# Requesting each expert matrix of a mixture-of-experts layer in two halves with a signal each

## The chip, the core and the metric

The kernel runs on one core of a Trainium2 chip. The metric is the device time of one execution in microseconds (us). Its engines are TensorE (PE in the profile, its weight loads PEld), VectorE (DVE), ScalarE (ACT), GpSimd (POOL) and SyncE (SP); the core's 16 DMA engines move data between device memory (HBM) and on-chip memory.

## What is computed

One decoder layer on 256 tokens of width 2048, in float32: two token mixers side by side (HGRN2 and a block attention), a mixture of experts, and a gated per-layer embedding with a last norm. The part that matters here is the mixture. Each token picks one of 4 groups and 2 of that group's 8 experts, so there are 32 experts. The reference, cut to the expert itself:

```python
def expert_block(args):
    xr, e = args
    return (jax.nn.silu(xr @ w_gate[e]) * (xr @ w_up[e])) @ w_down[e]
# w_gate, w_up: (32, 2048, 512); w_down: (32, 512, 2048); float32, 4 MB each
```

The results are weighted and added into the tokens they belong to.

## The kernel before

**Stages.** A dense stage streams 60 blocks of weights (`halves`, 2 MB each) through a ring of three buffers. Then come the experts, in passes of one expert and at most 32 of its tokens; with these inputs there are 32 passes, one for each expert. At the end a short dense stage (called PLE, 8 more blocks of 2 MB) and the last norm.

**One pass** (function `expert`, on PE). `half_hidden(acc[0], w_g)` multiplies the window of 32 tokens (`win`) with the gate matrix: 16 products, one for each chunk `k` of 128 rows of the contraction over 2048, which the profile shows as 32 records on line 1449. Then `combine` spreads the rows of the pass before over the tokens (line 1477, 16 records). `half_hidden(acc[1], w_u)` does the same with the up matrix. Small work follows: weights and the next window are turned (lines 1464, 1434, 1442), the hidden values are folded (line 1456). At last 16 products with the down matrix (line 1508, 32 records). DVE adds what `combine` left in PSUM (line 1113); ACT and DVE copy the rows of down out (lines 631 and 1105).

**Buffers.** Five slots hold one 4 MB matrix each (128 partitions of 32 KB). In the loop, from the third pass on, gate always goes to `slot_e` (the profile calls it `arena`), up to `slot_b` and down to `slot_a`: one buffer for each kind of matrix.

**Order on SP.** SP issues all the big transfers on one queue, in program order. In the loop it waits for `gate_done` of the pass whose gate matrix is used up and requests the next gate matrix (line 302), waits for `up_done` and requests up (line 305), waits for `down_done` and requests down (line 308). After the loop it requests three PLE blocks (line 362) without a wait. On PE, `expert` waits for each matrix's landing once, ahead of its first product:

```python
pe.wait_ge(gate_in, landed_at[0])
half_hidden(acc[0], w_g).then_inc(gate_done, 1)
```

The matrices lie in HBM as (expert, partition, 8192 floats), so that each partition's share of a matrix is one run of 32 KB.

Of the kernel before, what the change touches and what calls it, by code (L numbers as in the profile page):

```python
# [14 lines left out]
P = 128  # L15
# [3 lines left out]
DC = D // P  # L19
HEADS = 8  # L20
HW = HEADS * P
EXPERTS, GROUPS = 32, 4
# [10 lines left out]
HALF = 4096  # L33
# [77 lines left out]
def build_layer(nc, x, pt, halves, ple_proj, learned, router, consts, masks, w_gate, w_up, w_down, g_final, out):  # L111
    with ExitStack() as ctx:
# [3 lines left out]
        def sem(name):  # L116
            return ctx.enter_context(nc.semaphore(name))
# [103 lines left out]
        acc = [ctx.enter_context(nc.psum_tensor(f"acc{b}", [P, 512], F32)) for b in range(2)]  # L221
# [3 lines left out]

        raw_in = [sem(f"raw_in{n}") for n in range(RING)]
        ple_in = [sem(f"ple_in{n}") for n in range(RING)]
        a_in, b_in, c_in, d_in, e_in = [sem(f"slot_{n}_in") for n in "abcde"]
        gate_done, up_done, down_done = sem("gate_done"), sem("up_done"), sem("down_done")
        x_in = [sem(f"x_in{c}") for c in range(4)]  # L230
        first_in = [sem(f"first_in{q}") for q in range(PER_HALF - 1)]
# [49 lines left out]
        def _(sp):  # L281
# [15 lines left out]
            def one(e):  # L297

                return slice(e, e + 1) if isinstance(e, int) else bass.ds(e, 1)

            def load_gate(e, slot, landed_in):
                sp.dma_start(slot, w_gate[one(e)].rearrange("e p f -> (e p) f")).then_inc(landed_in, 16)

            def load_up(e, slot, landed_in):
                sp.dma_start(slot, w_up[one(e)].rearrange("e p f -> (e p) f")).then_inc(landed_in, 16)

            def load_down(e, slot, landed_in):
                sp.dma_start(slot, w_down[one(e)].rearrange("e p f -> (e p) f")).then_inc(landed_in, 16)

            for h in range(DENSE_HALVES):  # L310
                if h >= RING:
                    sp.wait_ge(lo_ready, PER_HALF * (h - RING + 1))
                if h:
                    load_dense(h, h % RING)
                if h == 0:
                    sp.dma_start(work[:, 0:7 * P], masks).then_inc(masks_in, 16)
                if h == FIRST_OUT // PER_HALF + 3:

                    sp.wait_ge(s["om_done"], 1)
                    sp.dma_start(wr, router).then_inc(s["router_in"], 16)  # L320
                    sp.wait_ge(bite_used, FIRST_OUT)
                    sp.wait_ge(s["sum_ready"], 8)
                    load_up(0, slot_e, e_in)
                if h == FIRST_OUT // PER_HALF + 5:
                    sp.wait_ge(s["merged_turned"], 4)
                    load_gate(0, slot_d, d_in)
                if h == (AT_ATT[1] + 20) // PER_HALF + 2:

                    sp.wait_ge(s["pT_ready"], 2)
                    for t in range(TT):  # L330
                        sp.dma_start(x_t[t], xv[t]).then_inc(s["x_again"], 16)

            sp.wait_ge(lo_ready, PER_HALF * (DENSE_HALVES - 1))
            load_down(0, slot_a, a_in)
            sp.wait_ge(bite_used, DENSE)
            load_gate(1, slot_b, b_in)
            load_up(1, slot_c, c_in)
            sp.wait_ge(gate_done, 1)
            load_down(1, slot_d, d_in)
            sp.wait_ge(up_done, 1)  # L340
            load_gate(2, slot_e, e_in)
            sp.wait_ge(up_done, 2)
            sp.dma_start(proj_sb, ple_proj).then_inc(s["proj_in"], 16)
            sp.dma_start(p_T, pt).then_inc(s["proj_in"], 16)
            load_up(2, slot_b, b_in)
            load_down(2, slot_a, a_in)
            sp.wait_ge(s["tab_ready"], 1)
            passes = sp.value_load(tab[0:1, PASSES:PASSES + 1], min_val=EXPERTS, max_val=MAX_PASSES)

            with sp.Fori(3, passes) as n:  # L350
                e = sp.value_load(tab[0:1, bass.ds(n, 1)], min_val=0, max_val=EXPERTS - 1)
# [829 lines left out]
        def _(pe):  # L1181
# [184 lines left out]
            for block in range(N_IN + N_UP + N_OUT):  # L1366
# [10 lines left out]
                for i in range(bites):  # L1377
# [5 lines left out]
                    for half in range(2):  # L1383
# [3 lines left out]
                        for n in range(2):  # L1387
                            k = 2 * i + n
# [40 lines left out]
            def dispatch(n):  # L1429

                pe.wait_ge(s["cols_ready"], n + 1)
                for t in range(TT):
                    for q in range(TILES):
                        ins = mm(mid[WIN * q:WIN * (q + 1), 512:1024], sel[:, t, :], x_t[t][:, 512 * q:512 * (q + 1)],  # L1434
                                 start=t == 0, stop=t == 1)
                ins.then_inc(s["xw_ready"], 1)

            def turn_window(n):

                pe.wait_ge(s["xw_out"], n + 1)  # L1440
                for b in range(4):
                    ins = nc.tensor.transpose(acc[0][:, P * b:P * (b + 1)], xw[:, P * b:P * (b + 1)], ident)
                ins.then_inc(s["winT_ready"], 1)

            def half_hidden(bank, w):

                for k in range(DC):
                    rows = slice(WIN * (k % TILES), WIN * (k % TILES + 1))
                    ins = mm(bank[rows, :], win[:, k, :], w[:, FE * k:FE * (k + 1)], start=k < TILES, stop=k >= DC - TILES)  # L1449
                return ins  # L1450

            def folded(k):

                into = (mid[:, 0:FC * WIN], acc[1][:, 0:FC * WIN])[k]
                for c in range(FC):
                    ins = mm(into[:, WIN * c:WIN * (c + 1)], gu_sb[:, FE * k + P * c:FE * k + P * (c + 1)], fold,
                             start=True, stop=True)
                ins.then_inc(s["folded"], 1)

            def turn_weights(m):  # L1460

                pe.wait_ge(s["pair_ready"], m + 1)
                for t in range(TT):
                    ins = nc.tensor.transpose(mid[:, P * t:P * (t + 1)], sel_pair[:, t, :], ident)
                ins.then_inc(s["selT_ready"], 1)

            def combine(m, v):

                if v == 0:
                    pe.wait_ge(s["selT_out"], m + 1)  # L1470
                    pe.wait_ge(s["rows_act"], m * 2 + 2)
                if v == 2:
                    pe.wait_ge(s["rows_dve"], m * 2 + 2)
                if v >= 4:
                    pe.wait_ge(s["added"], m * 8 + (COUNTED + v - 3))
                n, t = v // 2, v % 2
                mm(big[:, 512 * (v % 4):512 * (v % 4 + 1)], sel_T[:, t, :], y_sb[:, 512 * n:512 * (n + 1)],  # L1477
                   start=True, stop=True).then_inc(s["filled"], 1)

            def expert(m, slots, landed_at, begin=False):  # L1480

                (gate_in, w_g), (up_in, w_u), (down_in, w_d) = slots
                pe.wait_ge(s["win_ready"], m + 1)
                pe.wait_ge(gate_in, landed_at[0])
                half_hidden(acc[0], w_g).then_inc(gate_done, 1)
                if not begin:
                    for v in range(8):
                        combine(m + (-1), v)
                pe.wait_ge(up_in, landed_at[1])
                if not begin:  # L1490
                    pe.wait_ge(s["hid_ready"], m)
                half_hidden(acc[1], w_u).then_inc(up_done, 1)
                turn_weights(m)
                dispatch(m + 1)
                pe.wait_ge(s["selT_out"], m + 1)
                pe.wait_ge(s["gu_out"], m * 2 + 1)
                folded(0)
                turn_window(m + 1)
                pe.wait_ge(s["gu_out"], m * 2 + 2)
                folded(1)  # L1500
                pe.wait_ge(down_in, landed_at[2])
                pe.wait_ge(s["hid_ready"], m + 1)
                if not begin:
                    pe.wait_ge(s["added"], m * 8 + (COUNTED + -8))
                for n in range(4):
                    for c in range(FC):
                        rows = slice(WIN * c, WIN * (c + 1))
                        ins = mm(big[rows, 512 * n:512 * (n + 1)], hid[:, c, :],  # L1508
                                 w_d[:, D * c + 512 * n:D * c + 512 * (n + 1)], start=True, stop=True)
                ins.then_inc(down_done, 1)  # L1510
# [10 lines left out]
            dispatch(0)  # L1521
            turn_window(0)
            expert(0, ((d_in, slot_d), (e_in, slot_e), (a_in, slot_a)), (16, 16, 16), True)
            expert(1, ((b_in, slot_b), (c_in, slot_c), (d_in, slot_d)), (16, 16, 32))
            pe.wait_ge(s["proj_in"], 32)
            pe.wait_ge(s["rows_act"], 4)
# [12 lines left out]
            for b in range(N_PLE * IN_BITES):  # L1539
# [4 lines left out]
                for t in range(TT):  # L1544
                    for n in range(2):
                        k = k2 + n
# [70 lines left out]
```

## Time and profile before

| | us |
|---|---|
| device time, median of 3 runs (lowest, highest) | 1796.99 (1796.84, 1797.42) |
| the profiled execution: device time | 1796.21 |
| the profiled execution: span from first to last instruction | 1794.4 |
| PE busy in the span | 1630.7 (91%) |
| mean share of the DMA queue q1 over 16 engines | 75.0% |

All times in rows are counted from the span's start. The device time of the profiled execution is 1.8 us more than its span, and 0.8 us below the median of the three runs.

### The profile page before, as it was taken

The page shows a single profiled execution, that of the slowest core. Times are in us where ns is not written, and L with a number is a line of the kernel's source. Part 1 is how long each engine was busy: PE and PEld are TensorE (multiplying, and loading weights), DVE is VectorE, ACT ScalarE, POOL GpSimd, SP SyncE. Part 2 cuts the span into 40 slices and gives each one's busy share as a digit, 9 for nine tenths or more (in the row PEclk, how much of TensorE's full clock was granted, in tenths as well). Part 3 has the DMA queues.
Part 4 walks back from the last instruction along what each step waited for, and adds up shares of the span by engine and source line. Part 5 has one row for each costly group of instructions (what it writes and reads, how often), then busy time and mean ns, then how long its engine had stood idle before and what let it go on. Part 6 is the DMA issues. An engine that isn't in the chain of part 4 may idle for free.

```text
span 1794.4 us, 21452 instructions
## 1 busy us (share of the span) xinstructions
PE 1630.7 (91%) x8810; PEld 992.4 (55%) x8810; DVE 790.4 (44%) x1130; ACT 522.8 (29%) x747; POOL 7.6 (0%) x6
## 2 busy tenths in 40 slices
PE   7999999999999999899897889888888888887997
PEld 6888888888888888633332333232323333333585
DVE  4456666555554665442332323233333323232564
ACT  6543334445544444321111111111111010111364
POOL 0000000000010000000000000000000000000000
PEclk9999999999999999899998989898899889998999
DMA  8453444454455566589999999999999999999751
GB/s 313 178 187 141 150 179 166 163 188 165 164 222 201 188 252 271 234 342 377 432 432 432 432 432 431 432 432 432 431 432 432 432 431 432 432 430 432 316 200 49
DMA packets 26910, 556.92 MB, mean 310 GB/s; under 512 B 3056, under 2 KB 3184, under 8 KB 5232
## 3 DMA queue, kind: packets, MB, share of 16 engines
q1 hardware_dynamic: 26864, 556.25, 75.0%
q8 instruction: 35, 0.57, 0.1%
q14 instruction: 11, 0.09, 0.0%
HBM read 554.14 MB, written 2.10 MB: 310 GB/s over the span
## 4 chain that ended last, share of the span: by engine, by line
PE 57%; DMA 38%; ACT 2%; DVE 1%; issue 1%; SPq 0%; DVEq 0%; ACTq 0%
DMA arena<-in_w_gate 37%; PE acc L1261 12%; PE acc L1263 12%; PE acc L1262 12%; PE acc L1449 9%; PE big L1261 2%; PE big L1263 2%; PE big L1309 2%; PE big L1262 2%; PE big L1477 1%; PE big L1508 1%; DMA ring<-in_halves 1%; PE big L1517 1%; PE mid L1434 1%; ACT bite_hi L431 1%
## 5 line engine op out<-in xcount | busy, mean ns | idle before, releaser
L757 DVE TENSOR_TENSOR bite_lo<-ring,bite_hi 128x1024 fp32r<-128x1024 f32 x240 | 295.0, 1245 | 220.9 <-ACT bite_hi L431 220.2
L431 ACT ACTIVATE bite_hi<-ring 128x1024 fp32r<-128x1024 f32 x240 | 253.5, 1060 | 297.0 <-PE acc L1263 288.6
L1261 PE MATMUL acc<-bite_hi,hT_hi 128*128 128x512 f32 x832 | 328.9, 395 | 6.8 <-ACT work L474 3.3
L1263 PE MATMUL acc<-bite_lo,hT_hi 128*128 128x512 f32 x832 | 324.7, 390 | 0.0
L1262 PE MATMUL acc<-bite_hi,hT_lo 128*128 128x512 f32 x832 | 324.6, 390 | 0.0
L1113 DVE TENSOR_TENSOR y_all<-y_all,big 128x512 f32<-128x512 f32 x248 | 170.4, 688 | 263.0 <-PE big L1477 263.0
L1449 PE MATMUL acc<-arena,small 128*32 128x512 f32 x1024 | 150.8, 744 | 107.4 <-DMA arena<-in_w_gate 104.8
L1477 PE MATMUL big<-work,small 128*128 128x512 f32 x512 | 228.6, 599 | 1.2 <-ACT work L631 1.2
L1261 PEld LDWEIGHTS acc<-bite_hi,hT_hi 128*128 128x128 f32 x832 | 156.9, 189 | 41.5 <-DVE bite_lo L757 9.6
L1263 PEld LDWEIGHTS acc<-bite_lo,hT_hi 128*128 128x128 f32 x832 | 156.6, 188 | 33.0
L1262 PEld LDWEIGHTS acc<-bite_hi,hT_lo 128*128 128x128 f32 x832 | 156.9, 189 | 31.2
L1477 PEld LDWEIGHTS big<-work,small 128*128 128x128 f32 x512 | 94.5, 190 | 134.7 <-issue 132.6
L1508 PE MATMUL big<-slot_a,small 128*32 128x512 f32 x992 | 143.3, 730 | 19.6 <-DVE small L1099 10.8
L1449 PEld LDWEIGHTS acc<-arena,small 128*32 128x32 f32 x1024 | 36.4, 132 | 220.5 <-DMA arena<-in_w_gate 130.2
L1449 PE MATMUL acc<-slot_b,small 128*32 128x512 f32 x992 | 112.9, 595 | 0.0
L1105 DVE COPY work<-big 128x512 f32<-128x512 f32 x64 | 41.2, 686 | 158.6 <-PE big L1508 158.6
L614 ACT ACTIVATE small<-acc 128x512 f32<-128x512 f32 x32 | 19.1, 598 | 313.9 <-PE acc L1449 313.9
L631 ACT ACTIVATE work<-big 128x512 f32<-128x512 f32 x64 | 34.7, 595 | 199.0 <-PE big L1508 199.0
L1508 PEld LDWEIGHTS big<-slot_a,small 128*32 128x32 f32 x992 | 36.5, 129 | 101.7 <-issue 101.7
L609 ACT ACTIVATE small<-acc 128x512 f32<-128x512 f32 x32 | 19.1, 597 | 225.9 <-PE acc L1449 225.9
L1449 PEld LDWEIGHTS acc<-slot_b,small 128*32 128x32 f32 x992 | 29.4, 109 | 78.8 <-issue 78.0
L1434 PE MATMUL mid<-xtok,small 128*32 128x512 f32 x528 | 65.0, 611 | 1.6 <-DVE small L1025 1.6
(253 smaller groups left out, 1383.9 us busy)
## 6 DMA issues: line engine op xcount, KB each, us to landing
arena<-in_w_gate SPq DMA_DIRECT2D x31, 4096.0 KB, 23.6
slot_a<-in_w_down SPq DMA_DIRECT2D x31, 4096.0 KB, 23.6
slot_b<-in_w_up SPq DMA_DIRECT2D x30, 4096.0 KB, 22.8
ring<-in_halves SPq DMA_DIRECT2D x59, 2048.0 KB, 7.8
hT_all<-in_halves SPq DMA_DIRECT2D x6, 2048.0 KB, 8.5
arena<-in_w_up SPq DMA_DIRECT2D x1, 4096.0 KB, 18.5
slot_b<-in_w_gate SPq DMA_DIRECT2D x1, 4096.0 KB, 12.3
hT_all<-in_w_up SPq DMA_DIRECT2D x1, 4096.0 KB, 21.7
```

The lines of the kernel that those rows point to most:

```text
L431: nc.scalar.activation(bite_hi[:, BITE * buf:BITE * (buf + 1)], src, ACT.Copy).then_inc(hi_ready, 1)
L757: tt(bite_lo[:, at], ring[g // PER_HALF % RING][:, quarter:quarter + BITE], bite_hi[:, at].bitcast(F32), ALU.subtract).then_inc(lo_ready, 1)
L1105: nc.vector.tensor_copy(y_sb[:, 512 * k:512 * (k + 1)], big[:, 512 * k:512 * (k + 1)])\
L1113: tt(ys, x_t[v % 2][:, w] if first else ys, big[:, 512 * (v % 4):512 * (v % 4 + 1)], ALU.add)\
L1261: mm(dst, x_hi, y_hi, start=start, stop=False)
L1262: mm(dst, x_lo, y_hi, start=False, stop=False)
L1263: return mm(dst, x_hi, y_lo, start=False, stop=stop)
L1309: ins = mm(big[:, P * m:P * (m + 1)], k_h[:, h, P * b:P * (b + 1)], q_h[:, h, P * b:P * (b + 1)], start=True, stop=True)
L1434: ins = mm(mid[WIN * q:WIN * (q + 1), 512:1024], sel[:, t, :], x_t[t][:, 512 * q:512 * (q + 1)], start=t == 0, stop=t == 1)
L1449: ins = mm(bank[rows, :], win[:, k, :], w[:, FE * k:FE * (k + 1)], start=k < TILES, stop=k >= DC - TILES)
L1477: mm(big[:, 512 * (v % 4):512 * (v % 4 + 1)], sel_T[:, t, :], y_sb[:, 512 * n:512 * (n + 1)], start=True, stop=True).then_inc(s["filled"], 1)
L1508: ins = mm(big[rows, 512 * n:512 * (n + 1)], hid[:, c, :], w_d[:, D * c + 512 * n:D * c + 512 * (n + 1)], start=True, stop=True)
```

## The change

Every expert matrix is requested by two DMAs of 2 MB in place of one of 4 MB: chunks 0 to 7 of its 16 (for down: rows 0 to 255 of the 512 of its contraction), then the others. Each slot has two semaphores, one for each half. In HBM each matrix is laid out as two blocks, so that a partition's share of a half is one run of 16 KB. On PE gate and up wait for the first half ahead of product 0 and for the second ahead of product 8; down waits for both halves ahead of its first product. SP requests both halves of a matrix together, behind the one wait that stood there before. Lines of the changed kernel are 1 to 8 higher than before.

```diff
-        a_in, b_in, c_in, d_in, e_in = [sem(f"slot_{n}_in") for n in "abcde"]
+        a_in, b_in, c_in, d_in, e_in = [[sem(f"slot_{n}{half}_in") for half in range(2)] for n in "abcde"]
...
             def load_gate(e, slot, landed_in):
-                sp.dma_start(slot, w_gate[one(e)].rearrange("e p f -> (e p) f")).then_inc(landed_in, 16)
+                for half in range(2):
+                    sp.dma_start(slot[:, HALF * half:HALF * (half + 1)],
+                                 w_gate[half][one(e)].rearrange("e p f -> (e p) f")).then_inc(landed_in[half], 16)
...
-            def half_hidden(bank, w):
+            def half_hidden(bank, w, landed_in, landed_at):
 
                 for k in range(DC):
+                    if k % (DC // 2) == 0:
+                        pe.wait_ge(landed_in[k // (DC // 2)], landed_at)
                     rows = slice(WIN * (k % TILES), WIN * (k % TILES + 1))
...
-                pe.wait_ge(gate_in, landed_at[0])
-                half_hidden(acc[0], w_g).then_inc(gate_done, 1)
+                half_hidden(acc[0], w_g, gate_in, landed_at[0]).then_inc(gate_done, 1)
...
-                pe.wait_ge(up_in, landed_at[1])
                 if not begin:
                     pe.wait_ge(s["hid_ready"], m)
-                half_hidden(acc[1], w_u).then_inc(up_done, 1)
+                half_hidden(acc[1], w_u, up_in, landed_at[1]).then_inc(up_done, 1)
...
-                pe.wait_ge(down_in, landed_at[2])
+                for half in range(2):
+                    pe.wait_ge(down_in[half], landed_at[2])
...
-    rows = lambda w, n: a(w[0]).reshape(EXPERTS, n, P, -1).transpose(0, 2, 1, 3).reshape(EXPERTS, P, -1)
+    rows = lambda w, n: a(w[0]).reshape(EXPERTS, 2, n // 2, P, -1).transpose(1, 0, 3, 2, 4).reshape(2, EXPERTS, P, -1)
```

`load_up` and `load_down` change as `load_gate` does.

SP's instructions in the loop over the experts before, with what each waits for in brackets (the first ISA row works out the address of the expert):

```order
L302 ISA [waits gate_done]
L302 DMA arena<-in_w_gate 128x8192
L305 DMA slot_b<-in_w_up 128x8192 [waits up_done]
L308 DMA slot_a<-in_w_down 128x8192 [waits down_done]
L350 REGISTER_ALU
L350 COMPARE_AND_BRANCH
```

and in the changed kernel:

```order
L303 ISA [waits gate_done]
L303 DMA arena<-in_w_gate 128x4096
L303 ISA
L303 DMA arena<-in_w_gate 128x4096
L308 DMA slot_b<-in_w_up 128x4096 [waits up_done]
L308 DMA slot_b<-in_w_up 128x4096
L313 DMA slot_a<-in_w_down 128x4096 [waits down_done]
L313 DMA slot_a<-in_w_down 128x4096
```

Six transfers of half the size stand where three stood, in the same order and behind the same three waits.

PE's instructions at the head of a pass in the loop before, from the gate products to the first of `combine`:

```order
L1484 REGISTER_ALU [waits win_ready]
L1449 MATMUL acc<-arena,small 32x512 [waits slot_e_in]
L1449 MATMUL acc<-arena,small 32x512 x15
L1471 ISA [waits selT_out]
L1477 MATMUL big<-work,small 128x512 [waits rows_act]
```

and in the changed kernel:

```order
L1455 REGISTER_ALU [waits win_ready]
L1457 MATMUL acc<-arena,small 32x512 [waits slot_e0_in]
L1457 MATMUL acc<-arena,small 32x512 x7
L1457 MATMUL acc<-arena,small 32x512 [waits slot_e1_in]
L1457 MATMUL acc<-arena,small 32x512 x7
L1479 ISA [waits selT_out]
```

The one wait ahead of 16 products has become a wait ahead of the first 8 and a wait ahead of the last 8; nothing has changed its place otherwise.

## Rows read from the trace of the kernel before

**Rows 1.** The page, part 2: the span in 40 slices of 44.9 us.

```profile
PE   7999999999999999899897889888888888887997
DMA  8453444454455566589999999999999999999751
GB/s 313 178 187 141 150 179 166 163 188 165 164 222 201 188 252 271 234 342 377 432 432 432 432 432 431 432 432 432 431 432 432 432 431 432 432 430 432 316 200 49
```

**Rows 2.** The page, part 4: the chain that ended last.

```profile
PE 57%; DMA 38%; ACT 2%; DVE 1%; issue 1%; SPq 0%; DVEq 0%; ACTq 0%
```

**Rows 3.** Chain in order of time, head and tail of the loop: start, us, what.

```profile
847.41 20.54 DMA arena<-in_w_gate
...
1629.84 25.25 DMA arena<-in_w_gate
1655.09 0.04 issue
1655.14 6.21 PE acc L1449 x32
1661.34 7.06 PE big L1477 x16
```

**Rows 4.** Who waited for whom, PE, 868 to 1656: total us, times, longest.

```profile
PE acc L1449 <- DMA arena<-in_w_gate: 104.8, 28, 6.0
```

**Rows 5.** SP's DMA issues, timeline of 820 to 870: start, us, instruction.

```profile
824.63 0.35 SPq L302 DMA_DIRECT2D arena<-in_w_gate  x1
835.12 0.34 SPq L305 DMA_DIRECT2D slot_b<-in_w_up  x1
843.83 0.33 SPq L308 DMA_DIRECT2D slot_a<-in_w_down  x1
847.41 0.34 SPq L302 DMA_DIRECT2D arena<-in_w_gate  x1
```

**Rows 6.** The DMA view of 1000 to 1500: packets, then queue q1's share of 16 engines.

```profile
DMA packets 7421, 215.91 MB, mean 432 GB/s; under 512 B 832, under 2 KB 832, under 8 KB 832
...
q1 hardware_dynamic: 7421, 215.91, 100.3%
```

**Rows 7.** The DMA view of 1674.2 to 1686.4, where only 2 MB blocks move.

```profile
DMA packets 352, 5.24 MB, mean 430 GB/s; under 512 B 32, under 2 KB 32, under 8 KB 32
...
q1 hardware_dynamic: 352, 5.24, 100.9%
```

**Rows 8.** SP's DMA issues, timeline of 1600 to 1700.

```profile
1640.33 0.33 SPq L305 DMA_DIRECT2D slot_b<-in_w_up  x1
1649.19 0.33 SPq L308 DMA_DIRECT2D slot_a<-in_w_down  x1
1649.74 0.81 SPq L362 DMA_DIRECT2D hT_all<-in_halves  x2
1650.60 0.43 SPq L362 DMA_DIRECT2D arena<-in_halves  x1
```

**Rows 9.** Issues of 1649 to 1652: count, KB each, median us from issue to landing.

```profile
slot_a<-in_w_down SPq DMA_DIRECT2D x1, 4096.0 KB, 25.3
hT_all<-in_halves SPq DMA_DIRECT2D x2, 2048.0 KB, 31.9
arena<-in_halves SPq DMA_DIRECT2D x1, 2048.0 KB, 38.6
```

**Rows 10.** PE's timeline of the last two passes, idle time and its releaser in brackets.

```profile
1625.99 3.64 PE L1449 MATMUL acc<-arena,small 128*32 128x512 f32 x32 [1.76 <-DMA arena<-in_w_gate]
...
1645.50 3.64 PE L1508 MATMUL big<-slot_a,small 128*32 128x512 f32 x32 [0.72 <-DMA slot_a<-in_w_down]
1655.14 6.21 PE L1449 MATMUL acc<-arena,small 128*32 128x512 f32 x32 [6.00 <-DMA arena<-in_w_gate]
...
1677.07 5.34 PE L1508 MATMUL big<-slot_a,small 128*32 128x512 f32 x32 [0.57 <-DVE small L1099]
```

**Rows 11.** Stretches: us; busy PE, PEld, DVE, ACT, POOL; PEclk, DMA share, GB/s.

```profile
1626.00:1629.50 3.50, 3.50 (x32) 0.92 (x32) 0.65 (x3) 0.00 (x0) 0.00 (x0) 1.00 0.96 412
...
1655.20:1660.20 5.00, 5.00 (x24) 1.12 (x28) 0.00 (x0) 0.00 (x0) 0.00 (x0) 0.50 1.02 439
...
1677.50:1680.50 3.00, 3.00 (x20) 0.90 (x16) 0.00 (x0) 0.00 (x0) 0.00 (x0) 0.50 1.01 431
```

More of the change, by code:

```diff
@@ L301, in load_gate @@
             def load_gate(e, slot, landed_in):
-                sp.dma_start(slot, w_gate[one(e)].rearrange("e p f -> (e p) f")).then_inc(landed_in, 16)
+                for half in range(2):
+                    sp.dma_start(slot[:, HALF * half:HALF * (half + 1)],
+                                 w_gate[half][one(e)].rearrange("e p f -> (e p) f")).then_inc(landed_in[half], 16)
             def load_up(e, slot, landed_in):
-                sp.dma_start(slot, w_up[one(e)].rearrange("e p f -> (e p) f")).then_inc(landed_in, 16)
+                for half in range(2):
+                    sp.dma_start(slot[:, HALF * half:HALF * (half + 1)],
+                                 w_up[half][one(e)].rearrange("e p f -> (e p) f")).then_inc(landed_in[half], 16)
             def load_down(e, slot, landed_in):
-                sp.dma_start(slot, w_down[one(e)].rearrange("e p f -> (e p) f")).then_inc(landed_in, 16)
+                for half in range(2):
+                    sp.dma_start(slot[:, HALF * half:HALF * (half + 1)],
+                                 w_down[half][one(e)].rearrange("e p f -> (e p) f")).then_inc(landed_in[half], 16)
             for h in range(DENSE_HALVES):
@@ L1500, in expert @@
                 folded(1)
-                pe.wait_ge(down_in, landed_at[2])
+                for half in range(2):
+                    pe.wait_ge(down_in[half], landed_at[2])
                 pe.wait_ge(s["hid_ready"], m + 1)
```

## The prediction, made before the changed kernel was run

> **What bounds the kernel now.** I read the slices first [rows 1]. From the twentieth slice to the thirty-seventh the DMA engines are full and move 430 to 432 GB/s in every slice: this is the loop over the experts, some 800 of the 1794 us. The chain of work [rows 2] gives DMA 38% of the span, and in order of time [rows 3] it names one transfer again and again: from 847.41 on it is always the gate matrix that ends PE's wait. The waits say the same [rows 4]: 28 times PE waits for gate, 104.8 us in all, never over 6.0 us at a time. So in the loop PE has time to spare, and it gathers in front of gate.
>
> A reader could take those 104.8 us for the prize: if gate may begin with its first half, one 2 MB transfer earlier, the wait shrinks. The question is what a shorter wait frees. Gate lands at 847.41 + 20.54 = 867.95 and for the last expert at 1629.84 + 25.25 = 1655.09 [rows 3]. Between these stand 27 passes of three matrices, 81 loads in 787.14 us: **9.718 us for a load** of 4,194,304 bytes, which is 432 GB/s, the rate of the slices. The landings thus follow each other at the full rate of the 16 engines, whatever PE does. When PE gives a slot back earlier, SP's request only stands in the queue longer: the last down matrix is issued at 1649.19 and lands 25.3 us later [rows 8, 9], behind one and a half others. An earlier gate_done changes no landing while the queue never runs dry.
>
> So the loop is bound by bytes over rate, and the change can act in three places: the rate, the edge before the queue is full, and what PE does after the last gate has landed.
>
> **Term 1, the rate.** Bytes are the same, but they move in runs of 16 KB per partition rather than 32 KB, with twice the completion signals. In 1000 to 1500 there are 7421 packets, 832 of them the tiny ones of the signals, so 6589 of 32 KB, at 100.3% of 16 engines over 500 us: 1.003 x 8000 / 6589 = 1.218 us for one packet [rows 6]. The same queue moves 16 KB packets at full load right behind the last down matrix, in the PLE blocks: 352 - 32 = 320 packets at 100.9% over 12.2 us, 1.009 x 195.2 / 320 = 0.6155 us, twice which is 1.231 [rows 7]. That is 13 ns more for each 32 KB, and with 8 such packets per engine in a matrix 0.106 us more for a load: my upper end. But a share above 100% says that the records overlap a little, and more so for the small packets; divided by its share a packet takes 1.2142 and 0.6100 us, and the difference is 6 ns, 0.05 us for a load: my lower end. A third reading, without packets: the last down matrix lands at 1649.19 + 25.3 = 1674.5, the third PLE block at 1650.60 + 38.6 = 1689.2 [rows 8, 9]. Three blocks in 14.7 us are 4.90 us each, two of them 9.80, against 9.718 for one of 4 MB: 0.08 us more. It lies between the ends and measures landings, which is what PE waits for, so I take 0.08.
>
> How many loads count? From the edge on: SP issues gate at 824.63, up at 835.12, down at 843.83, gate at 847.41 [rows 5]. The gaps of 10.5 and 8.7 us are still PE's doing, and about one load long; from up at 835.12 on the queue stays filled. So up, down and gate, and then the 81: 84 loads, **+6.7 us** (+4.2 by 0.05, +8.9 by 0.106). I exclude a gain in this term, since the engines are already at 100%.
>
> **Term 2, the edge.** Up to 847 PE leads, with each request put off until PE has finished with a slot. There the change adds three waits on PE to a pass (the second halves), which are fulfilled long before. They cost nothing to about 0.04 us each (the "issue" piece ahead of a gate, 1655.09, is 0.04 [rows 3]); for three passes 0 to 0.4. SP issues each matrix with two instructions of 0.33 us instead of one [rows 5]. In the loop this lies beside a queue that still holds more than one load, and ahead of the first half nothing is added. I take +0.1 for both. In the loop PE's waits are hidden by its idle time in front of gate; that cover is 104.8 / 28 = 3.7 us of a pass [rows 4] and the waits are 0.12.
>
> **Term 3, the last pass.** Here the early start pays. After the last gate has landed PE works without a pause up to the end of the layer, so what it can do before that landing is gained, once. Gate runs from 1655.14 for 6.21 us after 6.00 us of idle time, at granted clock 0.50, the lower of the two levels (1.2 of 2.4 GHz); one pass earlier, after 1.76 us idle, it took 3.64 at 1.00 [rows 10, 11]. With halves the first half lands some 4.9 us ahead, at about 1650.2, and PE has been free since 1649.1 (1645.50 + 3.64). After the landing 8 products remain, 1.8 to 3.1 us (half of 3.64 and of 6.21). PE is then 3.1 to 4.4 us earlier. But the next thing is late at once: down. Its products start at 1677.07, 21.93 after gate's start, held by PE's own work; in the pass before, they started 1645.50 - 1625.99 = 19.51 after gate's start and waited for the down matrix itself [rows 10]. With term 1 in two loads that becomes 19.7. So the gain is cut at 21.93 - 19.7 = **-2.2 us**. A further gain is possible if down then runs at the upper clock (3.64 in place of 5.34, another -1.7); but the low stretch around 1677.5 [rows 11] came behind a thin stretch of PE, and an extra wait ahead of down makes it no thicker, so I take none. At the other end, if PE is held to the lower clock for longer, some of it is lost: -1. The range of the term is -3.9 to -1.
>
> **Sum.** 6.7 + 0.1 - 2.2 = +4.6 us. On the profiled execution's 1796.21 that is 1800.8; the median stands 0.8 higher, so 1796.99 + 4.6 = **1801.6 us**, 0.26% slower. By the ends: 4.2 - 3.9 = +0.3 and 8.9 + 0.4 - 1 = +8.3. One can tell from no change about 0.2% of this kernel, 3.6 us.
>
> **Rivals.**
>
> *The packets cost nothing.* If 16 KB packets run as fast as 32 KB ones, as they nearly would if all of the excess were a matter of records, terms 2 and 3 are left: 1796.99 + 0.1 - 2.2 = 1794.9, and with a remnant of 0.02 us a load (+1.7) 1796.6. For it: the engines show 430 and 432 GB/s, hardly apart. Against it: all three readings have the same sign. This rival ends on the other side, no change; the point from which it decides is a price of (3.6 + 2.2 - 0.1) / 84 = 0.068 us a load. Below that the time is within 0.2%. Chance 0.25, with the lower end of my own term 1 in it.
>
> The Trainium skill speaks for this rival, against my term 1: in "DMA: Bandwidth & Descriptors", section "Rules for kernel authors", it asks for 128 partitions and at least 1 MiB per DMA for full bandwidth, which a 2 MB half meets as well as 4 MB does. By that rule the time would be that of this rival.
>
> *Each request has a fixed cost in the queue.* If a DMA had a start or an end in which its engines stand still, 84 more of them would show in full: one microsecond each would give 1881. Rows 6 speak against it, with 100.3% of the engines' time taken by packets across 51 loads, and rows 9, where three blocks land 4.9 us apart. Chance under 0.01.
>
> The same page's section "Anatomy of one DMA" tells of about 2 us fixed per DMA, most of it the wait for the last write's receipt. The trace agrees only for a single transfer; in the full queue here it is hidden.
>
> *The halves don't land apart.* If the engines served both requests of a matrix at once, the first half would land with the second, PE would start no earlier and term 3 would go: 1796.99 + 6.8 = 1803.8. Against it: the loads of one queue land in the order of issue (25.3, 31.9, 38.6 us [rows 9]). Chance 0.06.
>
> *The last pass gives all it can, at no price for packets.* PE stays at the upper clock and saves 3.9 us: 1793.1, faster by 0.22%. It needs two unlikely ends together. Chance 0.05.
>
> **How the numbers follow.** My forecast 0.64, free packets 0.25, halves together 0.06, the full tail 0.05. Slower by over 0.2%: my forecast but for the share of its own range that lies under +3.6 (I put 0.04 there), and the third rival: 0.66. Within 0.2%: 0.25 + 0.04 = 0.29. Faster: 0.05. For the range I leave out about one in ten on each side: 1797.0 below, in the middle of the free packets, and 1804.8 above, past the halves that land together and the upper end of term 1 in part.
>
> **What would show each step.** (1) In the loop gate's landings stand 29.39 us apart rather than 29.15, the packets of 16 KB take 0.615 us each, the rate reads 428 to 430 GB/s. (2) PE's idle time ahead of gate splits in two, each piece about 3 us, with 16 records of line 1457 before the second; the landings don't move for it. (3) In the last pass down waits for its matrix, 19.7 us after the gate's second half. (4) Up to 824 nothing has moved by over 0.5 us. The prediction is wrong if the landings in the loop still stand at 29.15, or if the queue is ever found empty there, since then an early gate_done would count.

## The result, and the profile after

The changed kernel takes 1802.96 us (median of 7 runs, 1800.21 to 1803.58), the kernel before 1796.84 in the same comparison (7 runs, 1792.35 to 1797.42). The ratio is 1.0035, 95% interval 1.0024 to 1.0047: slower by 0.35%, some 6.3 us by the ratio (the two medians lie 6.1 apart), where 4.6 had been forecast. The profiled execution took 1803.58 us with a span of 1801.8; the one before had 1796.21 and 1794.4.

The page's slices, part 2, and the chain, part 4, of the changed kernel answer to [rows 1, 2]:

```profile
DMA  8453444454455566688999999999999999999751
GB/s 310 179 187 140 155 172 175 153 187 178 154 229 187 187 273 247 254 346 355 429 429 429 428 429 428 428 429 429 428 429 428 429 428 428 429 429 428 331 201 51
...
PE 56%; DMA 39%; ACT 2%; SPq 1%; issue 1%; DVE 1%; DVEq 0%; ACTq 0%
DMA arena<-in_w_gate 32%; PE acc L1267 12%; PE acc L1269 11%; PE acc L1268 11%; DMA slot_a<-in_w_down 7%; PE acc L1457 5%; PE big L1515 3%; PE big L1485 2%; PE big L1267 2%; PE big L1268 2%; PE big L1315 2%; PE big L1269 2%; DMA ring<-in_halves 1%; PE big L1524 1%; PE mid L1440 1%
```

The engines are as full as before, but move 428 to 429 GB/s where they moved 430 to 432. In the chain the down matrix (`slot_a`) has appeared beside gate: PE now waits for it too. The DMA view of 1000 to 1500 answers to [rows 6]:

```profile
DMA packets 14715, 214.26 MB, mean 429 GB/s; under 512 B 1638, under 2 KB 1638, under 8 KB 1638
...
q1 hardware_dynamic: 14715, 214.26, 100.7%
```

14715 - 1638 = 13077 packets of 16 KB, 1.007 x 8000 / 13077 = 0.616 us each, twice which is 1.232 against 1.218 before. Who waited for whom on PE, 868 to 1662 (total us, times, longest), answers to [rows 4]:

```profile
PE acc L1457 <- DMA arena<-in_w_gate: 86.0, 43, 3.0
PE big L1515 <- DMA slot_a<-in_w_down: 38.2, 23, 2.7
PE big L1515 <- DVE small L1105: 2.3, 4, 0.6
```

In the kernel before, the same view of 868 to 1656 had, beside the 104.8 for gate:

```profile
PE big L1508 <- DMA slot_a<-in_w_down: 8.8, 12, 0.9
PE big L1508 <- DVE small L1099: 8.6, 15, 0.6
```

Here is the trap of this change. PE's wait for gate has fallen from 104.8 to 86.0 us, and never lasts over 3.0 where it lasted up to 6.0. But PE that starts gate early arrives early at down, and stands there: 38.2 us in place of 8.8. The three kinds of wait together are 122.2 us before and 126.5 after. PE's spare time is set by the rate of the loads; the change moved it to another place.

PE's timeline (start, us, instruction, idle time ahead and what ended it in brackets), one gate in the loop and the last pass, answers to [rows 10]:

```profile
822.91 3.64 PE L1457 MATMUL acc<-arena,small 128*32 128x512 f32 x32 [1.86 <-issue]
...
901.44 2.40 PE L1457 MATMUL acc<-arena,small 128*32 128x512 f32 x16 [2.59 <-DMA arena<-in_w_gate]
...
1660.03 1.92 PE L1457 MATMUL acc<-arena,small 128*32 128x512 f32 x16 [1.11 <-DMA arena<-in_w_gate]
1664.92 1.92 PE L1457 MATMUL acc<-arena,small 128*32 128x512 f32 x16 [2.97 <-DMA arena<-in_w_gate]
...
1684.64 5.20 PE L1515 MATMUL big<-slot_a,small 128*32 128x512 f32 x32 [2.65 <-DMA slot_a<-in_w_down]
```

The second halves of gate stand at 901.44 and 1664.92, 26 passes apart: 763.48 / 26 = **29.36 us** for a pass. In the last pass the first half starts 4.89 us ahead of the second. In the kernel before, the chain has the gate at the same place of the loop as

```profile
871.85 25.46 DMA arena<-in_w_gate
897.31 0.04 issue
897.35 6.27 PE acc L1449 x32
```

and with the last one at 1655.14 [rows 10] that gives 757.79 / 26 = 29.15, so a pass has become 0.22 longer.

The span's +7.4 us can be split at three marks: the start of the third pass's gate, the start of the last gate (its second half after the change) and the start of the last down.

| stretch | before | after | difference |
|---|---|---|---|
| up to the third pass's gate | 820.78 | 822.91 | +2.1 |
| from there to the last gate | 834.36 | 842.01 | +7.7 |
| from there to the last down | 21.93 | 19.72 | -2.2 |
| from there to the end | 117.3 | 117.2 | -0.2 |

In the kernel before, the gate at 820.78 was this, in PE's timeline, with the down products of the second pass ahead of it:

```profile
799.85 3.64 PE L1508 MATMUL big<-arena,small 128*32 128x512 f32 x32 [0.43 <-issue]
804.98 13.97 PE L1517 MATMUL big<-hT_all 128*128 128x512 f32 x32 [1.49 <-DVE work L1105]
820.78 3.64 PE L1449 MATMUL acc<-arena,small 128*32 128x512 f32 x32 [1.83 <-issue]
```

and after the change, the same two of the front:

```profile
800.25 5.34 PE L1515 MATMUL big<-arena,small 128*32 128x512 f32 x32 [0.58 <-DVE small L1105]
807.08 13.97 PE L1524 MATMUL big<-hT_all 128*128 128x512 f32 x32 [1.49 <-DVE work L1111]
```

Of the +2.1 in the front, 1.7 are one group that ran at the lower clock here (5.34 in place of 3.64, the second pass's down), and 0.4 were there before it. The experiments ask whether that belongs to the change, where the price of the loads comes from, and what the early start is worth.

### The profile page after: what moved, and what is told of

Same layout as the page of the kernel before. It is cut to its first block, busy times and chain, and to the rows that moved or that the text cites. A ratio compares the mean times of both kernels' runs of the same rounds, so it can differ in the third digit from the quotient of the medians.

```text
span 1801.8 us, 21665 instructions
## 1 busy us (share of the span) xinstructions
PE 1629.3 (90%) x8810; PEld 991.3 (55%) x8810; DVE 790.4 (44%) x1130; ACT 523.1 (29%) x747; POOL 7.6 (0%) x6
## 4 chain that ended last, share of the span: by engine, by line
PE 56%; DMA 39%; ACT 2%; SPq 1%; issue 1%; DVE 1%; DVEq 0%; ACTq 0%
DMA arena<-in_w_gate 32%; PE acc L1267 12%; PE acc L1269 11%; PE acc L1268 11%; DMA slot_a<-in_w_down 7%; PE acc L1457 5%; PE big L1515 3%; PE big L1485 2%; PE big L1267 2%; PE big L1268 2%; PE big L1315 2%; PE big L1269 2%; DMA ring<-in_halves 1%; PE big L1524 1%; PE mid L1440 1%
## 5 line engine op out<-in xcount | busy, mean ns | idle before, releaser
L1485 PE MATMUL big<-work,small 128*128 128x512 f32 x512 | 241.6, 626 | 1.2 <-ACT work L637 1.2
L1457 PE MATMUL acc<-arena,small 128*32 128x512 f32 x1024 | 143.0, 686 | 91.6 <-DMA arena<-in_w_gate 89.0
L1485 PEld LDWEIGHTS big<-work,small 128*128 128x128 f32 x512 | 100.3, 202 | 154.3 <-issue 152.2
L1515 PE MATMUL big<-slot_a,small 128*32 128x512 f32 x992 | 136.1, 698 | 44.8 <-DMA slot_a<-in_w_down 40.9
L1457 PEld LDWEIGHTS acc<-arena,small 128*32 128x32 f32 x1024 | 30.2, 116 | 189.7 <-DMA arena<-in_w_gate 132.8
```

Source lines behind the costliest of these rows:

```text
L1515: ins = mm(big[rows, 512 * n:512 * (n + 1)], hid[:, c, :], w_d[:, D * c + 512 * n:D * c + 512 * (n + 1)], start=True, stop=True)
```

## The experiments

All kernels compute the whole layer. Each ratio is to the kernel before on the same chip.

| kernel | median us | ratio to before (95%) | us for a pass |
|---|---|---|---|
| changed kernel again | 1802.15 | 1.0034 (1.0021 to 1.0048) | 29.36 |
| halves, no early start | 1803.68 | 1.0040 (1.0027 to 1.0053) | 29.36 |
| one request, 16 KB runs | 1803.76 | 1.0035 (1.0021 to 1.0048) | 29.37 |
| one request, 8 KB runs | 1813.92 | 1.0112 (1.0094 to 1.0130) | 29.82 |
| two requests, 32 KB runs, even and odd partitions | 1795.55 | 1.0001 (0.9992 to 1.0011) | 29.19 |
| two requests, 32 KB runs, partitions 0-63 and 64-127 | 2740.90 | 1.5252 (1.5222 to 1.5281) | - |
| only gate in halves | 1797.50 | 1.0015 (1.0005 to 1.0025) | 29.21 |
| halves in the last pass alone | 1794.34 | 0.9993 (0.9983 to 1.0003) | 29.15 |
| the same, down begun early too | 1792.57 | 0.9987 (0.9978 to 0.9997) | 29.15 |

The time of a pass is the distance between the gates that PE waited for at about 900 us and in the last pass, divided by 26. A difference that is given in us from a ratio is the ratio's, not that of the two medians.

**The changed kernel again.**

> The changed kernel once more, so that the three others have it on their own chip. All theories: a pass of 29.36 us between two landings of gate, about 6.1 us over the kernel before (1803.0 us). If it stands within 2 us of the kernel before, the difference of the first comparison was one of chips.

The second comparison gives 1.0034, the first gave 1.0035. The difference stands.

**Without the early start.** Both halves are waited for ahead of product 0:

```diff
             def half_hidden(bank, w, landed_in, landed_at):
+                for half in range(2):
+                    pe.wait_ge(landed_in[half], landed_at)
                 for k in range(DC):
-                    if k % (DC // 2) == 0:
-                        pe.wait_ge(landed_in[k // (DC // 2)], landed_at)
```

> Halves as in the changed kernel, but PE waits for both before product 0, so that nothing starts early. My theory, by which the early start pays once, in the last pass, and what it pays is cut off by the landing of down: 2.2 us slower than the changed kernel, 8.3 us slower than the kernel before (1805.1 us), passes in the loop 29.36 us as before, down in the last pass held by PE's own work and starting some 22 us after gate. Rival, by which the early start pays in every pass: slower by far more, over 10 us over the changed kernel. Rival, by which it pays nothing: 1803.0 us.

1803.68 against 1802.15 for the changed kernel on the same chip: the early start is worth 1.5 us by the medians and 1.1 by the ratios, with intervals that overlap, so a gain of 10 us is excluded and one of 0 to 2.2 is not. The time lies between my 1805.1 and the 1803.0 of the rival by which the early start pays nothing, and doesn't exclude that rival. Passes are the same, 29.36, and PE's idle time is back where it was: 109.3 us ahead of gate and 9.2 for the down matrix. In its profile the last pass differs from what I expected:

```profile
1666.16 3.64 PE L1457 MATMUL acc<-arena,small 128*32 128x512 f32 x32 [2.33 <-DMA arena<-in_w_gate]
...
1685.79 5.34 PE L1515 MATMUL big<-slot_a,small 128*32 128x512 f32 x32 [0.84 <-DMA slot_a<-in_w_down]
```

This gate ran at the upper clock, and down stood for its matrix 19.63 us after it, without any early start. In such an execution there was nothing to gain. In the six profiled kernels with a whole gate in the last pass the distance from gate to down is 19.63, 19.67, 21.06, 21.07, 21.68 and 21.93 us; with the early start it is 19.51 to 19.73 in four profiles. So the gain up to down's start lies between 0 and 2.2 us, by the level at which PE's clock happens to stand in that pass; the mean is 20.84 - 19.65 = 1.2.

Up to the end of the layer less of it is left. After an early start down waits for its matrix and then takes 5.20 to 5.34 us in all four profiles; in the six others it takes 5.34 in three and 3.64, the time at the upper level, in three, as here with one request for each matrix:

```profile
1667.34 3.64 PE L1452 MATMUL acc<-arena,small 128*32 128x512 f32 x32 [2.11 <-DMA arena<-in_w_gate]
...
1687.01 3.64 PE L1511 MATMUL big<-slot_a,small 128*32 128x512 f32 x32 [0.88 <-DMA slot_a<-in_w_down]
```

From the start of the last gate to the end of the span the six need 135.26, 136.73, 136.73, 136.94, 138.98 and 139.26 us, 137.3 in the mean, and the four with the early start 136.88 to 136.96. The mean gain is then 0.4 us. The profile of before, against which the change gains 2.4, is the slowest of the six.

**Packets or requests?** Halving a matrix changed two things at once: the runs went from 32 to 16 KB, and the requests and signals doubled. First the runs alone, one request for each matrix:

```diff
-                sp.dma_start(slot, w_gate[one(e)].rearrange("e p f -> (e p) f")).then_inc(landed_in, 16)
+                sp.dma_start(slot.rearrange("p (h f) -> p h f", h=2),
+                             w_gate[:, one(e)].rearrange("h e p f -> (e p) h f")).then_inc(landed_in, 16)
```

> One request and one signal for a matrix as in the kernel before, but each partition's share comes as two runs of 16 KB from the two blocks in HBM. Theory of the packets (the price lies in the size of the runs): passes of 29.3 to 29.4 us, the packets 0.615 us, 8 us over the kernel before (1804 to 1805 us), since there is no early start either. Theory of the requests (the price lies in the number of requests and signals): passes of 29.15 us and 1797 us.

The DMA view of 1000 to 1500 of this kernel:

```profile
DMA packets 13891, 214.21 MB, mean 428 GB/s; under 512 B 817, under 2 KB 817, under 8 KB 817
...
q1 hardware_dynamic: 13891, 214.21, 100.6%
```

This kernel and the one without the early start lay the matrices out alike, and differ in the number of requests and signals alone: the passes are 29.37 and 29.36, the rates 428 and 429 GB/s. The price is in the runs. That the matrices also lie in HBM as two blocks here is not its cause: the PLE blocks, whose place in HBM nobody changed, take 0.6155 us for a 16 KB packet [rows 7], the halves 0.616. Then the dose: four runs of 8 KB (`h=4`, and the layout in four blocks).

> One request and one signal for a matrix, but four runs of 8 KB for each partition, from four blocks in HBM: the suspected cost three times over (24 packets more for each engine and matrix in place of 8). Theory of a fixed price for each packet: 3 x 0.07 = 0.21 us for a load, passes of 29.8 us, 84 x 0.21 + 2 = about 20 us over the kernel before (1816 us). Rival, by which runs under 32 KB cost a step once: passes of 29.36 us and 1804 us.

```profile
DMA packets 26555, 210.99 MB, mean 422 GB/s; under 512 B 800, under 2 KB 800, under 8 KB 800
...
q1 hardware_dynamic: 26555, 210.99, 101.3%
```

The time is 20 us over before by the ratio, and a pass takes 29.82 us. The extra over 29.15 is 0.67 us for 3 x 24 more packets on each engine, 9.3 ns for a packet; with 16 KB runs it is 0.215 us for 3 x 8, 9.0 ns. Three times the further packets cost three times as much, as a price that is fixed for each packet would have it. The rival of one step is out.

Then the requests alone. My first cut was by partitions, so that the runs stay whole:

```diff
-                sp.dma_start(slot, w_gate[one(e)].rearrange("e p f -> (e p) f")).then_inc(landed_in, 16)
+                for half in range(2):
+                    sp.dma_start(slot[64 * half:64 * (half + 1), :],
+                                 w_gate[one(e), 64 * half:64 * (half + 1)].rearrange("e p f -> (e p) f")).then_inc(landed_in[half], 16)
```

> Two requests of 2 MB and two signals for a matrix, but cut by partitions (0 to 63, 64 to 127), so that the runs stay at 32 KB; PE waits for both before product 0. Theory of the packets: passes of 29.15 to 29.2 us, packets 1.217 us, 1797 to 1798 us. Theory of the requests: passes of 29.36 us and about 1805 us.

Neither theory had this. It is 1.53 times as long, because the loads run at half the rate, with the engines full:

```profile
DMA packets 3990, 104.53 MB, mean 209 GB/s; under 512 B 800, under 2 KB 800, under 8 KB 800
...
q1 hardware_dynamic: 3990, 104.53, 100.3%
```

1.003 x 8000 / 3190 = 2.52 us for a 32 KB packet that takes 1.218 otherwise. So this run could not tell requests from runs, and a second cut was needed that reaches over all partitions:

```diff
-                    sp.dma_start(slot[64 * half:64 * (half + 1), :],
-                                 w_gate[one(e), 64 * half:64 * (half + 1)].rearrange("e p f -> (e p) f")).then_inc(landed_in[half], 16)
+                    sp.dma_start(slot[half::2, :],
+                                 w_gate[one(e), half::2].rearrange("e p f -> (e p) f")).then_inc(landed_in[half], 16)
```

> Two requests of 2 MB with 32 KB runs as in the kernel cut at partition 64, but cut into even and odd partitions, so that each request reaches over all 128. Theory A for the half rate of 209 GB/s there: it comes from writing into one half of the partitions at a time; then this kernel runs at 430 to 432 GB/s, passes of 29.15 to 29.2 us, 1796 to 1799 us, which would also show that a second request and signal cost nothing. Theory B: it comes from requests of 64 rows, four to an engine, whatever rows they are; then 209 GB/s again and some 2740 us.

```profile
DMA packets 8220, 215.67 MB, mean 431 GB/s; under 512 B 1638, under 2 KB 1638, under 8 KB 1638
...
q1 hardware_dynamic: 8219, 215.65, 100.2%
```

The rate is the one that theory A had forecast, and the ratio is 1.0001: two requests and two signals for each matrix cost nothing that the time can show (0.9992 to 1.0011), while 16 KB runs cost 0.35%. The pass is 29.19, 0.04 longer than before where 16 KB runs make it 0.22 longer. That is at most 1.1 us in all, and the two kernels with 16 KB runs, which also differ by the doubled requests, show none of it.

The cut at partition 64 also made each request read one block of 2 MB in HBM, and the even and odd cut reads every second run. But each PLE block is one block of 2 MB as well, and these move at 430 GB/s [rows 7]; so it is the half of the partitions, and not the block, that goes with the half rate.

**Only gate in halves.** `load_up` and `load_down` are those of the kernel before, with one signal each.

> Only gate in halves of 16 KB runs, up and down in one request of 32 KB runs (the first expert's up keeps two requests, because its slot is gate's in the next pass). Theory of the packets: a third of the price, 28 loads x 0.07 = +2.0 us, passes of 29.22 us; the early start in the last pass gives up to 2.2 us back, 0 where PE would have run that pass at the upper clock anyway. So 1796.7 to 1798.8 us, against some 1796.5 before. A rival by which each split matrix costs at the head of the loop alone, not for each load, gives passes of 29.15 us.

A third of the dose: passes of 29.21 us, as the price for each packet had it, ratio 1.0015. It does not win either. By the ratio it is 2.7 us slower (0.9 to 4.5) than before, where 28 x 0.07 = 2.0 us of price against 0 to 2.2 of gain would give 0 to 2.0.

**Halves only where they pay.** The loops of SP and PE end one pass earlier and the last pass is written out:

```diff
+            for i, (w, slot, landed_in, done) in enumerate(((w_gate, slot_e, e_in, gate_done), (w_up, slot_b, b_in, up_done),
+                                                            (w_down, slot_a, a_in, down_done))):
+                sp.wait_ge(done, n)
+                for half in range(2):
+                    sp.dma_start(slot[:, HALF * half:HALF * (half + 1)],
+                                 w[one(e), :, HALF * half:HALF * (half + 1)].rearrange("e p f -> (e p) f"))\
+                      .then_inc(last_in[i] if half else landed_in, 16)
...
             def half_hidden(bank, w, second=None):
                 for k in range(DC):
+                    if k == DC // 2 and second is not None:
+                        pe.wait_ge(second, 16)
```

> Everything as before the change, but in the 32nd pass, where PE finishes alone, the matrices come in two requests each and gate and up begin with their first half; down waits for both. The two loops on SP and PE are written for 32 passes, which is what these inputs give. My theory: passes of 29.15 us, no price but 3 x 0.1 us, and the gain of the last pass in full: down starts 19.5 to 19.7 us after gate's second half in place of 21.9. 1.9 us faster than before where that pass ran at the lower clock, nothing where it ran at the upper one: 1794.5 to 1796.5 us. Rival, by which the early start never pays: the time of before.

1794.34 is just under the forecast range of 1794.5 to 1796.5; by the ratio it is 1.3 us (0.07%) under before, within the forecast gain of 0 to 1.9 but not clear of no change. The mechanism is in its profile: the last gate's second half starts at 1660.00, down at 1679.62 after 2.55 us of idle time for its matrix, 19.62 apart. That idle time asks for the next step, down by halves too:

```diff
-                for n in range(4):
-                    for c in range(FC):
+                for part, n in [(0, n) for n in range(4)] if last[2] is None else [(h, n) for h in range(2) for n in range(4)]:
+                    if part and n == 0:
+                        pe.wait_ge(last[2], 16)
+                    for c in range(FC) if last[2] is None else (2 * part, 2 * part + 1):
```

> As the kernel with halves in the last pass alone, but down too begins there with its first half (products of chunks 0 and 1 for all four column blocks, then of 2 and 3). In the profile of the changed kernel down stood 2.65 us idle for its matrix in that pass. My theory: half of its products lie ahead of the landing, so its end comes 1.8 us earlier at the upper clock and 2.7 at the lower: 1792 to 1794.5 us, 2 to 4.5 us faster than before. Rival, by which PE's own work ahead of down binds already: the time of the kernel without this.

PE's timeline of its last pass:

```profile
1651.18 1.93 PE L1462 MATMUL acc<-arena,small 128*32 128x512 f32 x16 [1.26 <-DMA arena<-in_w_gate]
1655.98 2.54 PE L1462 MATMUL acc<-arena,small 128*32 128x512 f32 x16 [2.88 <-DMA arena<-in_w_gate]
...
1675.14 5.38 PE L1523 MATMUL big<-slot_a,small 128*32 128x512 f32 x32 [0.43 <-issue]
1681.70 3.70 PE L1490 MATMUL big<-work,small 128*128 128x512 f32 x8 [1.19 <-ACT work L642]
```

Down starts 19.16 us after gate's second half and no longer waits for its matrix; it ends 24.5 us after it, 2.7 earlier than in the first profile of before (21.93 + 5.34 = 27.3), but only 0.4 earlier than with halves in the last pass and down begun whole (19.62 + 5.34 = 25.0). The median is 2.2 us under before, ratio 0.9987 (0.9978 to 0.9997): a small gain, and the only version here whose interval lies below 1. Its interval overlaps that of the version without the last step, so the rival by which PE's own work binds already is not excluded by the times; in this profile PE's own work binds down now.

**A second look at the kernel before.**

> The kernel before once more, for a second profile. If the head of the loop and the clock of the last pass are a matter of the execution and not of the code, then the stretch from the third pass's gate to the first gate that PE waits for, 47.2 us in the first profile, comes out up to 1 us different, and the last pass's gate may run at the other level (3.64 in place of 6.21 us).

PE's timeline of the front and of the last pass:

```profile
766.50 9.74 PE L1449 MATMUL acc<-arena,small 128*32 128x512 f32 x64 [0.79 <-DVE small L1061]
...
824.84 1.50 PE L1449 MATMUL acc<-arena,small 128*32 128x512 f32 x12 [1.83 <-issue]
...
1661.67 5.34 PE L1449 MATMUL acc<-arena,small 128*32 128x512 f32 x32 [4.30 <-DMA arena<-in_w_gate]
...
1682.73 3.64 PE L1508 MATMUL big<-slot_a,small 128*32 128x512 f32 x32 [0.57 <-DVE small L1099]
```

The same code reaches the third gate at 824.84, 4.1 us later than in its first profile; its first gate and up took 9.74 us, where the timeline of the first profile has 7.07 for the same 64 records:

```profile
765.11 7.07 PE L1449 MATMUL acc<-arena,small 128*32 128x512 f32 x64 [0.79 <-DVE small L1061]
```

The stretch from the third gate to the first gate that PE waits for (874.79 in this profile) took 49.95 us in place of 47.22: 2.7 more, where I had expected up to 1. From the third gate to the last it needs 836.83 us in place of 834.36. So both the +2.1 of the front and 2.5 us of the stretch behind it lie within what one code does. The last gate took 5.34 us, neither wholly at the one level nor at the other. The single execution took 1800.17 us. Differences of that size between two profiles say nothing about an edit; the pass and the packet, which repeat in every profile, do.

One thing stays open here. In both profiles of before the second pass's down took 3.64 us, and the 1.7 us of the changed kernel's front come from that group. Of the four profiles of kernels with two waits ahead of down in every pass and loads at the full rate, three have it at 5.34, behind an idle time of 0.58 us; all seven with one wait there have it at 3.64, behind 0.43. The changed kernel may thus pay for its waits on PE here by the clock. No run parts this from chance.

## Why the prediction was right, and where its terms were off

**What bounds the kernel: right.** A gate wait of 104.8 us looked like a prize and was none, since the loads stood at the full rate. The early start in the loop moved PE's idle time from gate to down, and without it (both halves waited for) the pass has the same length. One detail differs: I had the idle time ahead of gate in two pieces of about 3 us in each pass; there were 43 pieces, 2.0 us in the mean, since much of it had gone to down.

**Term 1, the rate: right in kind, a little too large.** I took 0.08 us a load from three landings, between 0.05 and 0.106. The loop shows 0.215 / 3 = 0.072, so 84 loads cost 6.0 us and not 6.7. I had laid it to the smaller packets without a way to part them from the doubled requests; the runs with one request and with even and odd partitions did that: packets 9 ns each, requests nothing clear of noise.

**Term 2, the edge: the step that missed.** I had written that nothing up to 824 would move by over 0.5 us. It moved by 2.1, and in the kernel before, run again, by 4.1. The place where PE's clock falls between 760 and 810 is not fixed. Nor did I price what a wait on PE might do to the clock of the products behind it: whether the 1.7 us at the second pass's down are that stays open. From the third gate to the last the profile has +7.7, of which 6.0 are term 1; the other 1.7 are within the 2.5 us by which two profiles of the kernel before differ there.

**Term 3, the last pass: right in the profile, too large as a mean.** The step said that down would be next late, 19.7 us after gate's second half; it is 19.72, with 2.65 us of idle time for the down matrix, and the gain against that profile is the -2.2 of the sum. But the 21.93 of before was the slowest of six. Where the last gate runs at the upper clock the distance is 19.6 already, and nothing is gained. I had also left down's own time as it was and thought only of a gain from the upper clock there; the runs show the other side, 5.20 to 5.34 us after every early start and 3.64 in half of the profiles without. On average the term is -1.2 us up to down's start and -0.4 up to the end. I had bounded it from -3.9 to -1 and left out 0.

**The sum.** With the measured terms it is 6.0 + 0 - 0.4 = +5.6 us, against 1.0035 of 1796.84, +6.3 (4.3 to 8.4 by the interval). The forecast of +4.6 was near in part by luck: the price in the first term was 0.7 us too large, the gain in the last 1.8 too large, and the two errors partly cancel. What the terms do not explain, some 0.7 us, is within the interval and stays open.

**The rivals.** Free packets is out: the runs alone cost what the change costs. The rule of the Trainium skill that stood for it ("DMA: Bandwidth & Descriptors", "Rules for kernel authors": at least 1 MiB per DMA) holds for the request, which is free at 2 MB here, but the rate also depends on the run: 432, 429 and 422 GB/s for 32, 16 and 8 KB. Fixed costs in the queue, of a microsecond for each request, are out by the even and odd partitions, 1.0001. The about 2 us that the prediction took from the Trainium skill ("DMA: Bandwidth & Descriptors", "Anatomy of one DMA") stand there for requests that GpSimd issues; here SP issues, and the first request of the program, 64 KB, landed 1.9 us after its issue. The halves do land apart, 4.89 us in the last pass. The full tail at no price is out for the changed kernel; even where the packets' price is left out, with halves in the last pass alone, the gain is 0.07%, and 0.13% with down, and not the 0.22% of that rival.

## What to carry to other kernels

Before a wait is shortened, divide the bytes of a load by the distance between landings: where the queue already moves at full rate, a consumer that starts earlier only waits elsewhere, and the one place where it could gain here was behind the last landing. Split a transfer there and nowhere else, and keep the contiguous run of a partition as long as it is: each further packet had its price here, while a further request in the full queue had none that could be told from noise. For differences of 0.1 to 0.3%, compare what repeats in a profile (a pass, a packet) and not one stretch of one execution.

## What the hardware showed that I had not expected

**Half the partitions, half the rate.** Requests that each write partitions 0 to 63 or 64 to 127 ran at 209 GB/s, with all 16 engines full and packets of 2.52 us; the same bytes, runs and request sizes over even and odd partitions ran at 431. The Trainium skill advises against two transfers to disjoint partition halves ("DMA: Bandwidth & Descriptors", "Rules for kernel authors") because they share the engines and serialize; here the pair cost twice the time of one transfer over all partitions. What in the path limits them was not tried.

**A packet's price.** About 9 ns on each engine for every further packet, the same from 32 to 16 KB and from 16 to 8 KB.

**The clock as a source of spread.** In code that is the same, the first gate and up took 7.07 or 9.74 us, which makes 2.7 of the 4.1 us by which the two profiles of before stand apart at the third gate.

**The clock and the early start.** The granted clock, as the mean of an execution, was 0.958 to 0.964 in all 26 runs of the kernels that begin gate early in the loop (the changed kernel twice, only gate in halves), and 0.945 to 0.957 in all those of the others at the full rate, 0.949 to 0.951 in the kernel with the same halves and no early start. With the early start PE is never idle ahead of gate for over 3.0 us at a time in the loop; without it the longest such wait is 6.0 to 6.9 us in the profiles. In the stretch 900 to 1650 of the profiles the granted clock is 0.92 for the changed kernel and 0.90 for the one without the early start. The faster clock brought no time in the loop, since the loads bind there: 29.36 us for a pass in both.
